# Rope of the shared key started after the squares of its product instead of after the row's norm

### Which function is being tuned?

```python
n = rms_norm(h, mix_norm_g)
z = n @ w_in
a, gate, c_q, c_kv, k_r = jnp.split(z, [512, 1024, 1408, 1664], axis=-1)
...
q  = rms_norm(c_q,  q_norm_g)  @ w_uq      # latent of the queries, 384 wide
kv = rms_norm(c_kv, kv_norm_g) @ w_ukv     # latent of the keys and values, 256 wide
...
k_rot = rope(k_r, cos, sin)                # 32 wide, shared by all heads, not normed
```

### Which lines change?

The wait for the unit's reciprocal norm (semaphore `s_urc`, raised by GpSimd) moves from ahead of the rope to behind it, right ahead of the scaling that uses the norm. Ahead of the rope stands a wait for the unit's square (`s_usq`, raised by ScalarE). A q unit waits for the norm where it did.

```diff
@@ dve_stage1
-                    e.wait_ge(s_urc, n + 1)
+                    e.wait_ge(s_usq, n + 1)
                     if kind == "kv":
...
                         e.tensor_tensor(kr[:nb, 16:32], rtmp[:nb, 2, :], rtmp[:nb, 3, :], ALU.add).then_inc(s_rope, 1)
+                        e.wait_ge(s_urc, n + 1)
                         e.scalar_tensor_tensor(latkv[k % 2][:nb, 0:256], ps[:nb, bank, 0:256], statu[:nb, 3 * n + 2:3 * n + 3], gkv[:nb], ALU.mult, ALU.mult).then_inc(s_lat, 1)
                     else:
...
+                        e.wait_ge(s_urc, n + 1)
                         e.scalar_tensor_tensor(latq[k % 2][:nb, 0:384], ps[:nb, bank, 0:384], statu[:nb, 3 * n + 2:3 * n + 3], gq[:nb], ALU.mult, ALU.mult).then_inc(s_lat, 1)
```

### Where does the old version spend its time?

How to read it: one execution, slowest core, us unless ns; L and a number is a source line. 1 busy time by engine, 2 the same in 40 slices (tenths; PEclk the granted TensorE clock), 3 DMA queues, 4 the chain that set the end, 5 groups by cost and what they waited for, 6 DMA issues and landing times.

```text
span 1194.5 us, 26701 instructions; the slowest of 8 cores (1185.2 to 1194.5 us)
## 1 busy us (share of the span) xinstructions
PE 1069.3 (90%) x9015; PEld 588.5 (49%) x9124; DVE 688.0 (58%) x1197; ACT 729.7 (61%) x1175; POOL 367.1 (31%) x468
## 2 busy tenths in 40 slices
PE   2779999955888898899998998999999999999997
PEld 2445556943545465455554444444444444444443
DVE  2776763762455443543205996888888888822222
ACT  4666652458877887988994996555555555411111
POOL 3765642640211423232201222333333343300000
PEclk9879999877999998999998999999999999999999
DMA  8882215401111112110242872333223332223332
GB/s 232 184 220 90 56 5 93 89 11 14 14 13 14 14 5 63 29 29 28 58 87 66 234 214 41 63 56 55 53 54 54 54 53 41 66 71 112 119 122 88
DMA packets 92148, 88.53 MB, mean 74 GB/s; under 512 B 66448, under 2 KB 69520, under 8 KB 91756
## 3 DMA queue, kind: packets, MB, share of 16 engines
q1 hardware_dynamic: 81296, 64.58, 19.5%
q0 software_dynamic: 10720, 22.24, 11.5%
HBM read 86.84 MB, written 16.78 MB: 87 GB/s over the span
## 4 chain that ended last, share of the span: by engine, by line
PE 65%; SPq 17%; issue 6%; DVE 6%; POOL 2%; DMA 2%; ACT 1%; DVEq 0%; POOLq 0%; ACTq 0%
PE ps L1107 25%; SPq L591 14%; PE ps L1131 13%; PE ps L1019 6%; PE ps L844 4%; PE ps L1046 4%; PE ps L884 3%; PE ps L821 2%; PE ps L819 2%; SPq L596 2%; DVE h L1615 1%; DMA xt<-xp 1%; DVE n L1624 1%; SPq L600 1%; PE ps L1076 1%
## 5 line engine op out<-in xcount | busy, mean ns | idle before, releaser
L1262 ACT ACTIVATE PT<-ps 128x1024 bf16<-128x1024 f32 x320 | 296.4, 1046 | 55.0 <-PE ps L1019 53.6
L1107 PE MATMUL ps<-nT,wup 128*128 128x512 bf16 x1374 | 306.2, 380 | 4.9 <-DVE acc L1638 2.9
L1107 PEld LDWEIGHTS ps<-nT,wup 128*128 128x128 bf16 x1408 | 135.3, 97 | 166.1 <-issue 5.6
L1314 ACT ACTIVATE acc<-ps,vecs 128x512 f32<-128x512 f32 x176 | 127.1, 773 | 136.7 <-PE ps L1107 136.7
L1019 PE MATMUL ps<-QT,KT 96*128 96x512 bf16 (+6 forms) x672 | 189.3, 370 | 3.4 <-ACT PT L1262 0.4
L1046 PEld LDWEIGHTS ps<-Vt,PT 128*128 128x128 bf16 (+1 forms) x2496 | 112.1, 98 | 101.6 <-issue 65.6
L1046 PE MATMUL ps<-Vt,PT 128*128 128x65 bf16 (+1 forms) x2496 | 132.8, 195 | 26.9 <-ACT PT L1262 11.0
L777 POOL TENSOR_TENSOR actT<-sg,acc 128x510 bf16<-128x510 f32 x88 | 95.6, 1086 | 198.2 <-ACT sg L1321 196.2
L1636 DVE SCALAR_TENSOR_TENSOR acc<-ps,vecs,acc 128x510 f32<-128x510 f32 x176 | 130.9, 744 | 43.2 <-ACT acc L1314 43.1
L1131 PE MATMUL ps<-wdn,actT 128*128 128x512 bf16 x690 | 151.4, 379 | 0.7
L1638 DVE SCALAR_TENSOR_TENSOR acc<-ps,vecs,acc 128x510 f32<-128x510 f32 x176 | 131.7, 748 | 18.3
(11 more groups left out here) (187 smaller groups left out, 1446.4 us busy)
## 6 DMA issues: line engine op xcount, KB each, us to landing
xt<-xw SPq DMA_DIRECT2D x32, 512.0 KB, 4.5
wup<-wup POOLq DMA_DIRECT2D x22, 512.0 KB, 5.1
xt<-xp SPq DMA_DIRECT2D x16, 512.0 KB, 9.5
h_spill<-h SPq DMA_DIRECT2D x64, 128.0 KB, 2.4
h1r<-h_spill SPq DMA_DIRECT2D x16, 512.0 KB, 4.2
out<-outs SPq DMA_DIRECT2D x15, 512.0 KB, 2.9
wdn<-wdn POOLq DMA_DIRECT2D x22, 256.0 KB, 5.8
swT<-R SPq DMA_DIRECT2D x256, 8.0 KB, 1.8
```

Source lines behind the costliest of these rows:

```text
L1107: mm = e.matmul(ps[:, b0 + z, :], wups[j % 4][:, kc, z * 128:(z + 1) * 128], nT2[:, kc, k, 0:SEG], start=(kc == 0), stop=(kc == 7))
L1262: e.activation(PTs[g % 3][:nk, 0:w], ps[:nk, b0:b0 + 2, :].rearrange("p b c -> p (b c)")[:, 0:w], AF.Exp, scale=SCALE).then_inc(s_exp, 1)
L1314: e.activation(accs[m % 3][z][:], ps[:, up_bank(m) + z, :], AF.Identity, bias=vecs[:, V_FB + cc:V_FB + cc + 1], scale=vecs[:, V_FW + cc * ...
```

### How long did it take before?

| | us |
|---|---|
| median of 3 runs | 1195.22 (1191.47 to 1329.45) |
| profiled execution, own time | 1196.08 |
| profiled execution, span of the slowest core | 1194.5 |
| spans of the 8 cores | 1185.2 to 1194.5 |

### What was predicted before the run?

A loop through all engines was taken to bound the first 100 us, TensorE the rest. Six of nine rope passes at 0.9 us save 5.4 us: 1195.2 - 5.4 = 1189.8 us, within 1184.0 to 1196.0 us.

### Did it help?

The kernel needs nearly the same time, 0.34% less.

| | before | after |
|---|---|---|
| median of 10 runs each, us | 1195.11 | 1190.28 |
| profiled execution, slowest core, us | 1194.5 | 1191.0 |
| mean of the 8 cores' spans in it, us | 1189.0 | 1184.9 |

The ratio of after to before is 0.9966, 95% interval 0.9958 to 0.9975: about 4.1 us less (3.0 to 5.0), by the interval times 1195.1 us. That is faster, and far inside 2%. Three of the ten executions before took 1248 us or more, in a slower state of the chip that comes with any kernel, and the ratio leaves them out. The forecast was 1189.8 us.

What follows compares the result with a forecast made beforehand.

Steps and rivals of the forecast that it cites:

- The loop, not an engine, bounds the stage up to 100 us: First 100 us: a loop through all engines bounds; VectorE idled 16.9 us in 13 waits for GpSimd's power.
- The rope fits in the time from the end of the square to where the rope used to start: Kv units on VectorE: 0.98 us of rope fits the 1.55 us between square and power, so scaling can follow directly.
- Six of nine passes, 5.4 us: Before 100 us the chain of waits passes the rope nine times, about 8.1 us; six at 0.9 us were counted.
- the discount of a third: Before 100 us: some of the nine passes hand the lead to another wait, so six of nine are taken.
- Faster use meets later data: Before 100 us: ScalarE already waited 4.1 us for input and DMA engines are 8 tenths busy, so some passes gain nothing.
- The stage behind carries it to the end: After 100 us: TensorE's stage, at 9 tenths, should carry the 5.4 us gain to the end unchanged.
- The way to a slower time, more collisions on GpSimd: Earlier VectorE normalisation meets GpSimd's power: six more 1 us collisions, nothing gained, about 1201 us; slower by over 2%: 0.02.

Runs made afterwards that it cites:

- the pair with the light weights: Old waits and the change, each loading only 128 of 1024 columns in seven of eight gated-weight pieces: ratios to before 1.0007 and 0.9918.
- the light kernel with the old waits: The kernel before, with seven of eight gated-weight pieces cut to 128 of 1024 columns and the first piece used for all: ratio to before 1.0007.
- the light weights and the edit: The changed kernel with seven of eight gated-weight pieces cut to 128 of 1024 columns, the first piece used for all: ratio to before 0.9918.
- the second sample: The changed kernel as it is, run again on the chip of the run with weights asked for sooner: ratio to before 0.9971, median 1192.47 us.

### Why was the prediction right, and what it missed?

The measured ratio of the change is 0.9966 (0.9958 to 0.9975), about 4 us less. The main cause is that the six rope operations, 0.98 us in the trace, no longer stand between GpSimd's power and the scaling that closes the loop of the first stage. With the gated weights out of the way this was worth 9 to 11 us; about half is given back, because TensorE arrives at the first gated product before its weights do. 1189.8 us was forecast and 1190.28 measured, and that this is so near is in part luck: the loop gave more than forecast, and a wait that the forecast did not see took about as much back.

- **The loop, not an engine, bounds the stage up to 100 us: right.** VectorE's waits for the power at the kv units fell from 12.4 us on the median core to 5.0, and TensorE was ready for the first gated product at 73.5 us instead of 78.2. At the q units, whose waits the edit leaves as they were, they rose from 0.8 to 4.2 us.
- **The rope fits in the time from the end of the square to where the rope used to start: right, to within a tenth of a microsecond in the pass that was looked at.** In the trace after, the rope runs from 61.89 to 62.87 us, the power ends at 62.78, and the scaling starts at 62.88.
- **Six of nine passes, 5.4 us: near the measured 4 us, but not for the reason given.** The forecast counted nine passes of the chain through the rope at 0.9 us, 8.1 us, and kept six of them. The loop gives more than six, and a new wait takes about half of it back. With the gated weights cut to a fraction of their bytes, the edit was worth 9.8 us against before (0.9918, 0.9894 to 0.9943), while the cut alone gave nothing (1.0007). With the full weights merely requested four steps sooner, the edit and the earlier request together were worth 9.2 us (0.9923 of 1196.5 us). That is as much as the forecast's 8.1 us for all nine passes, and a little more; which passes paid was not counted. So the mis-sized term is the discount of a third: without the late weights no discount is seen, and with them about 5 us are lost, to something else than the inputs that the discount had in mind.
- **"Faster use meets later data": right in kind, wrong in place.** The forecast looked at ScalarE's waits for x, which grew only from 3.5 to 5.3 us on the median core. What hurt is the load of the gated columns of W_in. Before, it had always landed when TensorE came, and so showed in no wait; after, TensorE waited for it 1.0 to 8.0 us, 3.7 on the median core. From 58 to 80 us the DMA engines were already 0.94 busy on core 4; with other loads asked for sooner they are full (1.03), and the median time from request to landing of the weights rose from 8.9 to 14.0 us there, and by 1.3 to 5.1 us on the eight cores. The Trainium skill ("DMA: Bandwidth & Descriptors", section "Issuing engines are not separate DMA queues") says that transfers started from different engines run on the same 16 DMA engines and interleave. The trace agrees: x goes out from SyncE and the weights from GpSimd, and the landing of both grew together from 58 to 80 us on core 4, that of x from 5.5 to 9.9 us, that of the weights from 7.9 to 13.0.
- **The wait costs more than its own length.** On core 4 TensorE's granted clock, 1.00 before the wait, was 0.50 from 76 to 86 us; the wait ended at 80.5, so the first products after the wait ran at it too.
- **The edit on the units before the first gated product alone gave nothing that can be measured** (0.9990, 0.9971 to 1.0009): they bring TensorE there 3.3 us sooner, to wait 4.3 us. With the edit on the units behind it alone, the stretch from the first gated product to the end of the halo's four was 20.0 us long instead of 21.4; the time (0.9995, 0.9962 to 1.0028) is too uncertain to show a gain. In the change the same stretch is 19.4 us long.
- **The stage behind carries it to the end: right.** From the halo's end to the last gated product every kernel took 100 us on the median core. In the pair with the light weights the mean core gained 8.3 us by the last gated product and 9.9 us by the end.
- **The way to a slower time, more collisions on GpSimd: did not come.** The mean times of its four small operations, added up, were 2256 ns before and 2266 ns after on core 2 (26 to 90 us): the long ones moved from one operation to another (line 664 fell from 664 to 394 ns, line 673 rose from 621 to 715) and the sum did not grow. The Trainium skill ("SBUF — State Buffer", section "Who interferes with whom") says that a VectorE instruction with two SBUF inputs contends with a GpSimd instruction that reads SBUF. The trace agrees for the normalisation of x: it has two such inputs, and it is the one beside which the power took 1.54 us. Two of the six rope operations have two as well, but last only 0.18 us each, and a power beside them took 0.57 us.

Left open: in the profiled execution of the change the mean core was 2.8 us ahead at the last gated product and 4.2 us at the end. The last 1.4 us come between the first product of the attention scores (line 1019) and the first with wup (line 1107), 459.5 us on the mean core before and 458.1 after; single cores of the kernel before differ by 8 us there, and nothing was tried on it. How much of the 9 to 11 us is a higher clock was not separated either: from 58 to 80 us the granted clock was 0.69 to 0.92 on the cores before, 0.82 to 0.92 with the weights sooner and 0.84 to 1.00 with the light weights and the edit. The old waits with the weights asked for sooner were not run; that they would gain nothing is argued from the light kernel with the old waits, which gained nothing.

### What carries over to other kernels?

When a loop is shortened, list every load that the end of the faster stretch needs, and when it lands: one that lands just in time shows in no wait, yet caps the gain. Here an improvement of about 9 us was worth 4 until the requests of that load were moved four steps ahead, into a stretch where the DMA engines had room; once such a load is moved, judge the edit again. Work that does not need the value that an engine waits for belongs ahead of the wait, if the engine is idle there.

### What did the runs show of the hardware?

A load that competes can be issued sooner and still land later: on core 4, with the loop shortened, the last piece of the weights was issued 2.4 us sooner (63.8 instead of 66.2 us) and the longest landing rose from 12.3 to 16.6 us.

TensorE's clock fell while it waited and stayed low after it. On core 4 of the change TensorE stood idle from 72.4 to 80.5 us (stretches by window: busy time of each engine, granted clock, DMA share, GB/s):

```profile
74.00:76.00 2.00, 0.00 (x0) 0.00 (x0) 1.59 (x6) 1.72 (x5) 0.68 (x3) 0.98 1.01 277
76.00:80.00 4.00, 0.00 (x0) 0.00 (x0) 1.81 (x2) 0.21 (x2) 2.47 (x2) 0.50 1.03 296
80.00:86.00 6.00, 5.55 (x36) 3.95 (x37) 0.29 (x1) 0.98 (x4) 0.22 (x1) 0.50 0.46 118
86.00:88.00 2.00, 2.00 (x25) 1.80 (x26) 1.19 (x2) 2.00 (x6) 0.57 (x1) 0.96 0.00 0
```

The granted clock is 0.50, the lower of its two levels (1.2 GHz), from 76 to 86 us, through nearly 6 us of work, and is back at the upper level (1.00, 2.4 GHz) soon after. The first eight gated products took 1.01 us at 0.50, and 0.62 us at 1.00 in the kernel before. Over 80 to 100 us the mean granted clock was 0.85 on this core, 0.79 on the one that had stood idle 9.3 us for the weights with the edit on the first 17 units, and 0.90 on one that had stood 7.9 us in the second sample; in the changed kernel with the light load, which never waits for them, it was 1.00 on all eight cores. In the kernel before, where nothing waits for the weights, it was 0.91 on seven of the cores, so the wait is not the only thing that lowers it, and what the clock alone costs there was not tried.
